# Halo as four fp32 column tiles, x transposed on chip, g_final spread from one row

## The chip, the cores and the metric

The kernel runs on the 8 NeuronCores of one Trainium2 chip. Each core computes 128 of the 1024 tokens by itself; nothing passes between the cores. The time is that of the slowest core in device microseconds, the median of several executions. The profile is one execution, seen from the slowest core (core 0).

## The reference

A decoder block over x (1024 tokens, 1024 features, fp32), followed by a last RMSNorm:

```python
h = rms_norm(x, g_mix); proj = h @ w_in          # cb cc cx q k v gate_c gate_a
conv_y = cb * causal_depthwise_conv(cc * cx, conv_w)      # 3 taps over tokens
attn = sliding_window_sink_attention(rotary(q), rotary(k), v, sinks)   # window 128
merged = sigmoid(gate_c) * (conv_y @ w_conv_out) + sigmoid(gate_a) * (attn @ w_attn_out)
x = x + merged @ w_o
g, up = split(rms_norm(x, g_ffn) @ w_gate_up)    # d_ff 2816
x = x + (silu(g) * up) @ w_down
out = rms_norm(x, g_final)
```

The convolution has three taps, so a core's first two tokens need cc and cx of the last two tokens of the core before. This is the halo.

## The kernel before

**Weights.** All weights come in one stream of 36 chunks (35 of 2 MB and a last one of 1 MB), in the order kv, cc0, cx0, q0, q1, cc1, cx1, cb0, cb1, gc0, gc1, ga0, ga1, co0, ao0, co1, ao1, wo0, wo1, then g, u and d chunks of the FFN. A chunk is 8 tiles of 128 rows by 512 columns. SP loads them into six slots `w_raw` (L278); the load of chunk i waits until TensorE is done with chunk i-6. To compute in fp32 at the rate of fp32r, each chunk is split: ScalarE writes `w_hi` (L667, three slots), VectorE then writes `w_lo = w_raw - w_hi` over `w_raw` in place (L918), both mostly in halves of a chunk. Activations are split in the same way into a_hi, a_lo (own tokens) and b_hi, b_lo.

**TensorE** takes the chunks in stream order. `k8` (L380) makes 24 matmuls of 512 columns for a chunk: a_hi by w_hi, a_lo by w_hi, a_hi by w_lo, for the tiles of one half and then of the other, and runs `between` after the first half. Between the chunks and their halves stand the small products of the attention: `score` (L504, fp32, contraction over 64 rows), `weigh_values` (L524, fp32, 64 output columns), and transposes (`turn`, L438).

**The halo** is in the tensor `halo`, 128 columns wide, of which two columns hold the high and two the low part of the last two tokens of the core before, the rest zeros. For each of cc0, cx0, cc1, cx1, `k8` has a second target, `halo_bank`: 8 matmuls with w_hi and 8 with w_lo, of 512 columns, behind the chunk's own 24. ScalarE copies four rows of the result (`leave_halo`), TensorE transposes them (`turn_halo`, L540), VectorE adds high and low part and multiplies cc by cx (`gate_halo`).

**x** comes twice: features first, in two halves, as the first transfers (h_f), and again in token order (512 KB, L296, behind chunk gc0's load), for the residual sum at L1123. **g_final** comes as 128 equal rows (512 KB, L300) for the last norm.

**Head.** TensorE runs 34 warm-up matmuls on zeros (L447) while the first data come. ScalarE and VectorE split h and the eight eighths of chunk kv. ScalarE also squares h_f (`square_first`, into cb) and hp_f; GpSimd halves the squares three times by adding (L337), and TensorE sums them by matmuls with ones (`sum_squares`, L465) between the halves of cc0. From this come the row norms, and only then can k, v and all later results leave PSUM.

**Order.** Each engine's order is written out by hand; waits are semaphores. On VectorE `split_after(name)` splits the second half of one chunk and the first of the next, and the softmax steps stand between these splits.

Of the kernel before, what the change touches and what calls it, by code (L numbers as in the profile page):

```python
# [15 lines left out]
F32 = mybir.dt.float32  # L16
F32R = mybir.dt.float32r
# [6 lines left out]
P = 128  # L24
D = 1024
# [14 lines left out]
HALO_ROWS = 2 * HALO_TOKENS  # L40
# [31 lines left out]
WARM_UP = 34  # L72


TURNS = ["k", "q0", "q1", "p0", "u0", "p1", "p2", "u1", "p3", "cb0",
# [10 lines left out]
TABLE = {"keep_cur": P, "take_cur": P, "halo_rows": P, "prev_bias": 1, "rope_cos": 2 * ROT,  # L86
# [10 lines left out]
def block_kernel(nc, x_own_d, xt_own_d, xt_prev_d, w_stream, g_final_d, first_table_d, table_d, out_d):  # L97
    with ExitStack() as ctx:
        def sb(name, shape, dt=F32):
            return ctx.enter_context(nc.sbuf_tensor(name, shape, dt))  # L100

        def sem(name):
            return ctx.enter_context(nc.semaphore(name))
# [29 lines left out]
        v = sb("v", [P, 2, KV])  # L133
        scores = [sb(f"scores{i}", [P, GROUP, P]) for i in range(2)]
# [7 lines left out]
        halo = nc.alloc_sbuf_tensor_at("halo", [P, KT, P], F32R, offset=at)  # L142
# [3 lines left out]
        halo_c = tanh_c[0:HALO_ROWS, :].rearrange("p (w n) -> p w n", w=2)  # L146
# [3 lines left out]
        g_final = u_t[:].rearrange("p k t -> p (k t)")[:, 0:D]  # L150
        h_g = q[:].rearrange("p (k t) -> p k t", t=P)
# [7 lines left out]
        keep_cur, take_f, halo_rows, prev_bias, rope_cos, rope_sin, taps, sink = columns(table, TABLE)  # L159
# [10 lines left out]
        halo_lo, halo_sum = (sb(n, [P, KT, HALO_TOKENS]) for n in ("halo_lo", "halo_sum"))  # L170
# [9 lines left out]
        x_loaded = sem("x_loaded")  # L180
# [12 lines left out]
        halo_ready = sem("halo_ready")  # L193
# [15 lines left out]
        halo_turned, halo_half, halo_u = sem("halo_turned"), sem("halo_half"), sem("halo_u")  # L209
# [8 lines left out]

        halo_ps = sum_ps[:, N:N + 8 * HALO_ROWS].rearrange("p (k r) -> p k r", r=HALO_ROWS)

        halo_out = [wide_ps[:, N:2 * N], sum_ps[:, N:2 * N], sum_ps[:, 0:N], sum_ps[:, N:2 * N]]
# [45 lines left out]
        @block.sync  # L267
        def _(sp):
            def load_weights(i, parts=None):
                slot = i % RAW_SLOTS  # L270
                if i >= RAW_SLOTS:

                    sp.wait_ge(chunk_done, i - RAW_SLOTS + 1)
                step = EIGHTHS // LOADS[i]
                for j in range(LOADS[i]) if parts is None else parts:
                    part = eighths_of(i, step * j, step * (j + 1))
                    here = w_stream[i, P * part.start:P * part.stop].rearrange("(p n) -> p n", p=P)
                    sp.dma_start(w_raw[slot][:, part], here).then_inc(part_loaded(i, j)[0], 16)  # L278
# [24 lines left out]

            sp.wait_ge(stored, 32)
# [44 lines left out]
        def _(pe):  # L349
# [3 lines left out]
            HALO = ((halo, 0, 0), (halo, 0, 1))  # L353
# [92 lines left out]
            for _ in range(WARM_UP):  # L446
# [6 lines left out]
            def halo_bank(n, *waits):  # L453
                return halo_out[n], HALO, waits
# [5 lines left out]
            k8("kv", [(kv_ps[1], OWN, ()), (kv_ps[0], PREV, ())], ready=("h0", "prev0"), steps=KT)  # L460
# [8 lines left out]
            k8("cc0", [own_bank("cc0"), halo_bank(0, (halo_ready, 2))], between=sum_squares)  # L469
# [18 lines left out]
            k8("cx0", [own_bank("cx0"), halo_bank(1, (kv_read, 4))], between=turn_keys)  # L488
# [46 lines left out]
            def turn_halo(half):  # L535

                pe.wait_ge(halo_read, 2 * half + 2)
                for w in range(2):
# [16 lines left out]
            k8("cx1", [own_bank("cx1"), halo_bank(3, (halo_u, 1))], between=lambda: turn_probs(0, (q_t_ready, 1)))  # L555
# [36 lines left out]
            k8("co1", [(proj("co1"), CONV, ())])  # L592
# [10 lines left out]
            own_k8("ao1")  # L603
            k4("wo0", 0, "merged0", True, False, between=turn_merged(1))
# [47 lines left out]
        def _(act):  # L652
# [38 lines left out]
            split_h(1)  # L691
            square_first(0, h_f)
            split_high(0, 1)
            split_prev(0)
            split_prev(1)
            square_first(1, hp_f)

            act.wait_ge(setup_done, 3)
            act.wait_ge(split_hi, SPLIT["prev1"])
            copy(halo[:, :, 0:HALO_TOKENS], b_hi[:, :, P - HALO_TOKENS:P].bitcast(F32), halo_ready)  # L700
            split_high(1, 0, 4)
            act.wait_ge(split_lo, SPLIT["prev1"])
            copy(halo[:, :, HALO_TOKENS:HALO_ROWS], b_lo[:, :, P - HALO_TOKENS:P].bitcast(F32), halo_ready)
            split_high(1, 4)
# [37 lines left out]
            def leave_halo(which):  # L742
                if which >= 2:

                    act.wait_ge(halo_turned, 1)
                copy(halo_c[:, which % 2, :], halo_out[which][0:HALO_ROWS, :], halo_read, rstd_halo[0:HALO_ROWS, :])
# [98 lines left out]

            act.wait_ge(chunk_done, AT["co1"] + 1)
# [63 lines left out]
        def _(dve):  # L910
            V = nc.vector

            def split_low(i, first, end):

                part = eighths_of(i, first, end)
                dve.wait_ge(w_hi_ready, split_count(i, end))
                hi, raw, lo = w_hi[i % HI_SLOTS][:, part], w_raw[i % RAW_SLOTS][:, part], w_lo[i % RAW_SLOTS][:, part]
                V.tensor_tensor(lo, raw, hi.bitcast(F32), ALU.subtract).then_inc(w_lo_ready, end - first)  # L918
# [25 lines left out]
            V.memset(halo[:].bitcast(F32), 0.0).then_inc(setup_done, 1)  # L944
# [44 lines left out]
            def gate_halo(half):  # L989

                dve.wait_ge(halo_turned, half + 1)
                if half:
                    dve.wait_ge(halo_u, 1)
                V.tensor_copy(halo_lo[:], halo_ps[:, :, HALO_TOKENS:]).then_inc(halo_half, 1)
                dve.wait_ge(halo_half, 2 * half + 1)
                V.tensor_tensor(halo_sum[:], halo_ps[:, :, 0:HALO_TOKENS], halo_lo[:], ALU.add).then_inc(halo_half, 1)
                dve.wait_ge(halo_half, 2 * half + 2)
                V.tensor_tensor(u_t[:, 4 * half:4 * half + 4, 0:HALO_TOKENS], halo_sum[:, 0:4, :], halo_sum[:, 4:8, :],
                                ALU.mult).then_inc(halo_u, 1)
# [119 lines left out]
            dve.wait_ge(x_loaded, 16)  # L1119
# [74 lines left out]
            dve.wait_ge(final_loaded, 16)  # L1194
# [13 lines left out]
def shape_constants():  # L1208
# [9 lines left out]
    shared = {"ident": np.eye(P, dtype=f32), "keep_cur": (j[:, None] <= j[None, :]).astype(f32),  # L1218
# [91 lines left out]
```

## Time and profile before

| what | us |
|---|---|
| time, median of 3 runs | 256.83 (256.8 to 257.03) |
| the profiled execution's own time | 257.59 |
| its span, core 0 | 255.8 |
| spans of the 8 cores | 254.3 to 255.8 |
| TensorE busy (matmul) | 247.3 |
| VectorE busy | 211.7 |
| ScalarE busy | 184.4 |
| data moved by a core | 77.59 MB, mean 303 GB/s |

The span runs from the first to the last instruction of a core. Matmuls overlap in the pipeline, so their durations overlap too; the chain of waits gives their true pace. Both dies ran at 0.99 or more of TensorE's full clock.

### The profile page before, as it was taken

What the parts mean: (1) busy time and instruction counts of PE and PEld (TensorE: products, weight loads), DVE (VectorE), ACT (ScalarE), POOL (GpSimd) and SP (SyncE); (2) the same over time, 40 slices, a digit from 0 to 9 for tenths busy, and PEclk for the clock granted to TensorE, in tenths of its full rate; (3) what the DMA queues carried; (4) which work ended last, traced back from release to release, by engine and by line L of the source; (5) the groups of instructions that cost most, each with busy time, mean ns of one, the idle gap of its engine ahead of it and who ended that gap; (6) DMA issues with size and microseconds to landing.
All of it is one profiled execution on the core that took longest, in us unless ns stands there. A gap on an engine that the chain in (4) does not pass through costs nothing.

```text
span 255.8 us, 3094 instructions; the slowest of 8 cores (254.3 to 255.8 us)
## 1 busy us (share of the span) xinstructions
PE 247.3 (97%) x1142; PEld 197.4 (77%) x1142; DVE 211.7 (83%) x196; ACT 184.4 (72%) x201; POOL 14.6 (6%) x28
## 2 busy tenths in 40 slices
PE   7989999999999999999999999999999999999990
PEld 6758888787787777778888877888888888887880
DVE  4395499687596999997899988999999959759774
ACT  4538595789877989667976693997967585486913
POOL 0226410041000000000000000000000000000000
PEclk9999999999999999999999999999999999999999
DMA  7999999999999999999999999999999999999102
GB/s 138 285 337 329 322 337 324 352 324 340 322 328 340 318 341 324 328 341 296 300 322 345 337 338 342 329 343 327 338 333 350 327 331 329 331 336 310 61 0 82
DMA packets 12974, 77.59 MB, mean 303 GB/s; under 512 B 1440, under 2 KB 1696, under 8 KB 4256
## 3 DMA queue, kind: packets, MB, share of 16 engines
q1 hardware_dynamic: 12672, 77.06, 91.9%
q10 hardware_dynamic: 288, 0.34, 0.4%
q8 instruction: 9, 0.15, 0.2%
q14 instruction: 5, 0.04, 0.1%
HBM read 76.87 MB, written 0.52 MB: 303 GB/s over the span
## 4 chain that ended last, share of the span: by engine, by line
PE 88%; DVE 5%; DMA 3%; ACT 2%; issue 1%; SPq 0%; DVEq 0%
PE proj_ps L380 45%; PE sum_ps L400 11%; PE wide_ps L380 11%; PE sum_ps L380 8%; PE wide_ps L400 4%; PE turn_ps L438 4%; DMA h_f<-in_xt_own 3%; DVE w_lo L918 3%; PE wide_ps L504 2%; PE sum_ps L524 2%; ACT w_hi L667 1%; DVE x L1187 1%; PE sum_ps L540 0%; ACT cb L686 0%; DVE a_lo L930 0%
## 5 line engine op out<-in xcount | busy, mean ns | idle before, releaser
L918 DVE TENSOR_TENSOR w_lo<-w_raw,w_hi 128x2048 fp32r<-128x2048 f32 (+2 forms) x82 | 162.7, 2022 | 18.4 <-ACT w_hi L667 18.3
L667 ACT ACTIVATE w_hi<-w_raw 128x2048 fp32r<-128x2048 f32 (+1 forms) x80 | 134.0, 1719 | 16.2 <-DMA w_raw<-in_w_stream 12.1
L380 PE MATMUL proj_ps<-w_hi,a_hi 128*128 128x512 f32 x160 | 44.9, 402 | 0.0
L380 PE MATMUL proj_ps<-w_hi,a_lo 128*128 128x512 f32 x160 | 43.1, 391 | 0.0
L380 PE MATMUL proj_ps<-w_lo,a_hi 128*128 128x512 f32 x160 | 42.9, 390 | 0.0
L380 PEld LDWEIGHTS proj_ps<-w_hi,a_lo 128*128 128x128 f32 x160 | 29.9, 188 | 6.7 <-DVE a_lo L930 0.2
L380 PEld LDWEIGHTS proj_ps<-w_lo,a_hi 128*128 128x128 f32 x160 | 30.0, 188 | 6.5 <-DVE w_lo L918 0.2
L380 PEld LDWEIGHTS proj_ps<-w_hi,a_hi 128*128 128x128 f32 x160 | 28.6, 188 | 6.1 <-issue 1.0
L400 PE MATMUL sum_ps<-w_hi,b_hi 128*128 128x512 f32 x44 | 17.2, 391 | 0.0
L400 PE MATMUL sum_ps<-w_hi,b_lo 128*128 128x512 f32 x44 | 17.1, 389 | 0.0
L400 PE MATMUL sum_ps<-w_lo,b_hi 128*128 128x512 f32 x44 | 12.2, 389 | 0.0
L447 PE MATMUL sum_ps<-b_hi 128*128 128x512 f32 x34 | 10.0, 463 | 1.5 <-DVE b_hi L943 1.5
L380 PE MATMUL wide_ps<-w_hi,a_hi 128*128 128x512 f32 x40 | 11.0, 397 | 0.0
L380 PE MATMUL wide_ps<-w_hi,a_lo 128*128 128x512 f32 x40 | 10.7, 390 | 0.0
L380 PE MATMUL wide_ps<-w_lo,a_hi 128*128 128x512 f32 x40 | 10.7, 389 | 0.0
L447 PEld LDWEIGHTS sum_ps<-b_hi 128*128 128x128 f32 x34 | 7.8, 233 | 3.3 <-DVE b_hi L943 1.5
L400 PEld LDWEIGHTS sum_ps<-w_lo,b_hi 128*128 128x128 f32 x44 | 8.3, 188 | 1.7
L400 PEld LDWEIGHTS sum_ps<-w_hi,b_lo 128*128 128x128 f32 x44 | 8.3, 188 | 1.7
L400 PEld LDWEIGHTS sum_ps<-w_hi,b_hi 128*128 128x128 f32 x44 | 8.3, 188 | 1.7
L654 ACT ACTIVATE b_hi<-turn_ps 128x512 fp32r<-128x512 f32 (+1 forms) x8 | 4.5, 566 | 6.8 <-PE turn_ps L438 6.8
L380 PEld LDWEIGHTS wide_ps<-w_hi,a_lo 128*128 128x128 f32 x40 | 7.5, 188 | 1.6
L380 PEld LDWEIGHTS wide_ps<-w_lo,a_hi 128*128 128x128 f32 x40 | 7.5, 188 | 1.6
(162 smaller groups left out, 280.5 us busy)
## 6 DMA issues: line engine op xcount, KB each, us to landing
w_raw<-in_w_stream SPq DMA_DIRECT2D x68, 1024.0 KB, 18.0
w_raw<-in_w_stream SPq DMA_DIRECT2D x12, 256.0 KB, 8.7
h_f<-in_xt_own SPq DMA_DIRECT2D x2, 256.0 KB, 4.9
hp_f<-in_xt_prev SPq DMA_DIRECT2D x2, 256.0 KB, 8.4
x<-in_x_own SPq DMA_DIRECT2D x1, 512.0 KB, 24.9
u_t<-in_g_final SPq DMA_DIRECT2D x1, 512.0 KB, 12.3
out_tokens<-x SPq DMA_DIRECT2D x1, 256.0 KB, 2.3
out_tokens<-x ACTq DMA_DIRECT2D x1, 256.0 KB, 2.6
```

The source lines that it names most:

```text
L380: last = nc.tensor.matmul(out, st[:, k, :], weights[meets_low][:, cols(k)], start=(k == 0 and j == 0), stop=(k == KT - 1 and j == len(pass ...
L400: return nc.tensor.matmul(ps[:, cols(n)], st[:, base + k, :], w[:, at:at + N], start=first, stop=final)
L438: last = nc.tensor.transpose(bank[:, j, :], src, ident)
L447: last = nc.tensor.matmul(sum_ps[:, 0:N], b_hi[:, 0, :], b_hi[:, 0:4, :], start=True, stop=True)
L504: last = nc.tensor.matmul(wide_ps[:, slot * 2 * P:(slot + 1) * 2 * P], q_t[rows, 2 * g + j, :], k_t[rows, g // 2, :, :].rearrange("p a k - ...
L524: last = nc.tensor.matmul(sum_ps[odd * HEAD:(odd + 1) * HEAD, 2 * g * P:2 * (g + 1) * P], v[:, own, kv_head * HEAD:(kv_head + 1) * HEAD], ...
L654: return nc.scalar.activation(dst, src, ACT.Copy, scale=scale).then_inc(done, 1)
L667: nc.scalar.activation(w_hi[i % HI_SLOTS][:, part], w_raw[i % RAW_SLOTS][:, part], ACT.Copy).then_inc(w_hi_ready, step)
L918: V.tensor_tensor(lo, raw, hi.bitcast(F32), ALU.subtract).then_inc(w_lo_ready, end - first)
L1187: V.tensor_tensor(x[:, cols(n)], sum_ps[:, cols(n)], x[:, cols(n)], ALU.add).then_inc(x3_ready, 1)
```

## The change

The halo is computed from the raw fp32 weights and h, in fp32, without a split. Its stationary is 32 columns wide, of which two are the tokens; four tiles of 32 output columns stand side by side, each for its own two of the eight contraction tiles, so the result lies in four groups of 32 partitions. `turn_halo` becomes a matmul with `halo_pick`, which adds the four groups and transposes. As w_lo overwrites w_raw, VectorE's splits of the four chunks wait for the halo matmuls. x in token order is made by transposes of h_f into PSUM and two copies of ScalarE. g_final comes as one row, and TensorE spreads it over the partitions between the halves of co1. The square of h_f stands three eighths of chunk kv later on ScalarE, that of hp_f behind the halo's copy. The warm-ups become 28.

```diff
-WARM_UP = 34
+WARM_UP = 28
 # SP
-                if i == AT["gc0"]:
-                    sp.dma_start(x[:], x_own_d).then_inc(x_loaded, 16)
-                if i == AT["wo0"]:
-                    sp.wait_ge(tap_step, 2 * (TAPS - 1))
-                    sp.dma_start(g_final, g_final_d).then_inc(final_loaded, 16)
+                if i == AT["co1"]:
+                    sp.wait_ge(turned, TURN["p3"])
+                    sp.dma_start(g_row[:], g_final_d).then_inc(final_loaded, 16)
 # TensorE
+            def turn_tokens(half):
+                pe.wait_ge(xt_loaded[half], 16)
+                pe.wait_ge(first_table_loaded, 16)
+                turn(f"x_{half}", [h_f[:, 4 * half + j, :] for j in range(4)])
+            for n in range(WARM_UP):
...
+                if n == WARM_UP // 2 + 4:
+                    turn_tokens(0)
+            def halo_half(name, half):
+                i = AT[name]
+                pe.wait_ge(*part_loaded(i, half))
+                for j in range(4):
+                    rows = slice(HALO_COLS * j, HALO_COLS * (j + 1))
+                    k = 4 * half + j
+                    last = nc.tensor.matmul(halo_out[HALO_OF.index(name)][rows, :], halo[:, k, :],
+                                            w_raw[i % RAW_SLOTS][:, cols(k)], start=(half == 0), stop=(half == 1))
+                last.then_inc(halo_done, 1)
+            k8("kv", ..., between=lambda: turn_tokens(1))
-            k8("cc0", [own_bank("cc0"), halo_bank(0, (halo_ready, 2))], between=sum_squares)
+            halo_half("cc0", 0)
+            halo_half("cc0", 1)
+            own_k8("cc0", between=squares_and_halo)      # sum_squares, halo_half("cx0", 0)
+            halo_half("cx0", 1)
-            k8("cx0", [own_bank("cx0"), halo_bank(1, (kv_read, 4))], between=turn_keys)
+            own_k8("cx0", between=turn_keys)
 # turn_halo, 8 of
-                        last = nc.tensor.transpose(halo_ps[:, w * 4 + j, :], halo_c[:, w, j * P:(j + 1) * P],
-                                                   ident[0:HALO_ROWS, 0:HALO_ROWS])
+                        last = nc.tensor.matmul(halo_ps[:, w * 4 + j, :], halo_c[:, w, j * P:(j + 1) * P], halo_pick,
+                                                start=True, stop=True)
-            own_k8("q1")
+            own_k8("q1", between=halo_cc1)               # both halves of cc1's halo
-            k8("cc1", [own_bank("cc1"), halo_bank(2)], between=lambda: score(0))
+            own_k8("cc1", between=score_and_halo)        # score(0), halo_half("cx1", 0)
+            halo_half("cx1", 1)
-            k8("cx1", [own_bank("cx1"), halo_bank(3, (halo_u, 1))], between=lambda: turn_probs(0, (q_t_ready, 1)))
+            own_k8("cx1", between=lambda: turn_probs(0, (q_t_ready, 1)))
+            def spread_gain():
...
+                for n in range(2):
+                    last = nc.tensor.matmul(wide_ps[:, cols(n)], keep_cur[0:1, :], g_row[0:1, cols(n)],
+                                            start=True, stop=True)
+            k8("co1", [(proj("co1"), CONV, ())], between=spread_gain)
 # ScalarE
             split_high(0, 0, 1)
             split_h(1)
+            split_high(0, 1, 4)
             square_first(0, h_f)
-            split_high(0, 1)
+            split_high(0, 4, 7)
+            for half in range(2):
+                act.wait_ge(turned, TURN[f"x_{half}"])
+                copy(x[:, cols(half)], turn_ps[half][:].rearrange("p k t -> p (k t)"), x_ready)
+            split_high(0, 7)
 # VectorE
+                if STREAM[i] in HALO_OF:
+                    dve.wait_ge(halo_done, 2 * HALO_OF.index(STREAM[i]) + (1 if end <= EIGHTHS // 2 else 2))
             gate_u(0)
-            split_after("cx0")
+            split_low(AT["q1"], 4, 8)
             gate_halo(0)
-            split_after("q0")
+            split_low(AT["cc1"], 0, 4)
+            split_low(AT["cc1"], 4, 8)
+            split_low(AT["cx1"], 0, 4)
+            softmax_start(0)
             split_low(AT["cx1"], 4, 8)
-            softmax_start(0)
             split_low(AT["cb0"], 0, 4)
             softmax_end(0)
```

## Rows read from the trace of the kernel before

**Rows 1.** Engine totals of the page: busy us, share of the span, instructions.

```profile
PE 247.3 (97%) x1142; PEld 197.4 (77%) x1142; DVE 211.7 (83%) x196; ACT 184.4 (72%) x201; POOL 14.6 (6%) x28
```

**Rows 2.** The strips of 40 slices: share of the DMA engines, and GB/s.

```profile
DMA  7999999999999999999999999999999999999102
GB/s 138 285 337 329 322 337 324 352 324 340 322 328 340 318 341 324 328 341 296 300 322 345 337 338 342 329 343 327 338 333 350 327 331 329 331 336 310 61 0 82
```

**Rows 3.** Waits, ScalarE: us in total, times, longest.

```profile
ACT w_hi L667 <- DMA w_raw<-in_w_stream: 12.1, 11, 1.6
```

**Rows 4.** Timeline of VectorE: start, us, line, operation, xcount [idle before <-releaser].

```profile
79.93 0.75 DVE L1005 COPY_PREDICATED scores<-take_cur,wide_ps 128x512 f32<-128x512 uint8 x1 [1.04 <-ACT scores L765]
...
88.29 2.31 DVE L1040 SCALAR_TENSOR_TENSOR h_f<-u_t,table,h_f 128x128 f32<-128x128 f32 x8
...
92.50 4.49 DVE L918 TENSOR_TENSOR w_lo<-w_raw,w_hi 128x2048 fp32r<-128x2048 f32 x2
...
97.31 0.69 DVE L1023 TENSOR_TENSOR scores<-scores,inv_denom 128x512 f32<-128x512 f32 x1
```

**Rows 5.** DMA issues: operands, queue, count, size, us to landing.

```profile
x<-in_x_own SPq DMA_DIRECT2D x1, 512.0 KB, 24.9
u_t<-in_g_final SPq DMA_DIRECT2D x1, 512.0 KB, 12.3
```

**Rows 6.** The chain of waits, head and first halo: start, us, what.

```profile
9.83 0.95 ACT cb L686
...
27.23 0.34 PE wide_ps L465 x4
27.57 2.89 PE proj_ps L380 x12
30.46 3.73 PE wide_ps L380 x16
```

**Rows 7.** The chain of waits, later pieces on TensorE.

```profile
46.80 0.58 PE sum_ps L540 x8
47.39 8.39 PE proj_ps L380 x36
...
58.97 1.06 PE wide_ps L504 x8
...
87.48 1.01 PE sum_ps L524 x8
88.50 2.96 PE proj_ps L380 x12
...
99.02 0.44 PE turn_ps L438 x4
...
110.90 27.25 PE proj_ps L380 x120
```

**Rows 8.** Groups by line and shape, TensorE: busy us, mean ns.

```profile
L380 PE MATMUL proj_ps<-w_hi,a_lo 128*128 128x512 f32 x160 | 43.1, 391 | 0.0
...
L524 PE MATMUL sum_ps<-pt_cur,v 128*64 128x256 f32 x16 | 2.4, 379 | 0.0
```

**Rows 9.** Timeline of TensorE inside one weigh_values.

```profile
87.68 0.39 PE L524 MATMUL sum_ps<-pt_all,v 128*64 128x256 f32 x2
87.89 0.39 PE L524 MATMUL sum_ps<-pt_cur,v 128*64 128x256 f32 x2
```

**Rows 10.** Timelines of VectorE and GpSimd at the head.

```profile
11.33 2.51 DVE L918 TENSOR_TENSOR w_lo<-w_raw,w_hi 128x512 fp32r<-128x512 f32 x2 [2.17 <-ACT w_hi L667]
14.63 2.49 DVE L918 TENSOR_TENSOR w_lo<-w_raw,w_hi 128x512 fp32r<-128x512 f32 x4
...
10.86 3.30 POOL L337 TENSOR_TENSOR cb<-cb 128x512 f32<-128x512 f32 x3 [10.02 <-ACT cb L686]
```

**Rows 11.** Timeline of ScalarE from the first norm on.

```profile
27.61 0.26 ACT L707 ACTIVATE rms<-wide_ps,eps 128x2 f32<-128x2 f32 x1 [2.34 <-PE wide_ps L465]
...
29.99 5.53 ACT L667 ACTIVATE w_hi<-w_raw 128x2048 fp32r<-128x2048 f32 x3
```

More of the change, by code:

```diff
@@ L192, in block_kernel @@
         gained = sem("gained")
-        halo_ready = sem("halo_ready")
+        halo_ready, halo_done = sem("halo_ready"), sem("halo_done")
         ones_ready, first_squared, square_sums, mean_ready = (sem(n) for n in (
@@ L217, in block_kernel @@
         kv_ps = {1: sum_ps[:, 0:N], 0: sum_ps[:, N:2 * N]}
-        halo_ps = sum_ps[:, N:N + 8 * HALO_ROWS].rearrange("p (k r) -> p k r", r=HALO_ROWS)
-        halo_out = [wide_ps[:, N:2 * N], sum_ps[:, N:2 * N], sum_ps[:, 0:N], sum_ps[:, N:2 * N]]
+        halo_ps = sum_ps[:, N:N + 8 * HALO_TOKENS].rearrange("p (k r) -> p k r", r=HALO_TOKENS)
+        halo_out = [wide_ps[:, N:2 * N], turn_ps[1][:].rearrange("p k t -> p (k t)"), sum_ps[:, 0:N], sum_ps[:, N:2 * N]]
+        HALO_OF = ["cc0", "cx0", "cc1", "cx1"]
         def proj(name):
@@ L451, in own_bank @@
                 return proj(name), OWN, ()
-            def halo_bank(n, *waits):
-                return halo_out[n], HALO, waits
+            def halo_half(name, half):
[7 more added lines that the diff above has]
+                last.then_inc(halo_done, 1)
             def own_k8(name, **how):
                 k8(name, [own_bank(name)], **how)
-            k8("kv", [(kv_ps[1], OWN, ()), (kv_ps[0], PREV, ())], ready=("h0", "prev0"), steps=KT)
+            k8("kv", [(kv_ps[1], OWN, ()), (kv_ps[0], PREV, ())], ready=("h0", "prev0"), steps=KT,
+               between=lambda: turn_tokens(1))
             def sum_squares():
@@ L467, in sum_squares, with squares_and_halo @@
                 last.then_inc(mean_ready, 1)
-            k8("cc0", [own_bank("cc0"), halo_bank(0, (halo_ready, 2))], between=sum_squares)
+            pe.wait_ge(halo_ready, 1)
+            halo_half("cc0", 0)
+            halo_half("cc0", 1)
+            def squares_and_halo():
+                sum_squares()
+                halo_half("cx0", 0)
+            own_k8("cc0", between=squares_and_halo)
+            halo_half("cx0", 1)
             pe.wait_ge(table_loaded, 16)
@@ L547, in _, with halo_cc1, score_and_halo @@
             pe.wait_ge(u_ready, 1)
-            own_k8("q1")
+            def halo_cc1():
+                pe.wait_ge(kv_read, 4)
+                halo_half("cc1", 0)
+                halo_half("cc1", 1)
+            own_k8("q1", between=halo_cc1)
+            pe.wait_ge(halo_read, 2)
             turn_queries(0)
             pe.wait_ge(q_read, 1)
-            k8("cc1", [own_bank("cc1"), halo_bank(2)], between=lambda: score(0))
+            def score_and_halo():
+                score(0)
+                pe.wait_ge(halo_u, 1)
+                halo_half("cx1", 0)
+            own_k8("cc1", between=score_and_halo)
+            halo_half("cx1", 1)
             turn_queries(1)
@@ L591, in _ @@
             pe.wait_ge(conv_gated, 1)
-            k8("co1", [(proj("co1"), CONV, ())])
+            def spread_gain():
+                pe.wait_ge(final_loaded, 16)
+                pe.wait_ge(prev_copied, GROUP)
+                pe.wait_ge(scores_merged, GROUP)
+                for n in range(2):
+                    last = nc.tensor.matmul(wide_ps[:, cols(n)], keep_cur[0:1, :], g_row[0:1, cols(n)],
+                                            start=True, stop=True)
+                last.then_inc(gain_spread, 1)
+            k8("co1", [(proj("co1"), CONV, ())], between=spread_gain)
             def turn_merged(half):
@@ L691, in _ @@
             split_h(1)
+            split_high(0, 1, 4)
             square_first(0, h_f)
-            split_high(0, 1)
+            split_high(0, 4, 7)
[3 more added lines that the diff above has]
+            split_high(0, 7)
             split_prev(0)
             split_prev(1)
+            act.wait_ge(setup_done, 3)
+            copy(halo[:, :, 0:HALO_TOKENS], hp_g[:, :, P - HALO_TOKENS:P], halo_ready)
             square_first(1, hp_f)
[L698 to L704, printed above, removed]
+            split_high(1)
             act.wait_ge(mean_ready, 1)
@@ L742, in leave_halo @@
             def leave_halo(which):
+                act.wait_ge(halo_done, 2 * which + 2)
                 if which >= 2:
                     act.wait_ge(halo_turned, 1)
-                copy(halo_c[:, which % 2, :], halo_out[which][0:HALO_ROWS, :], halo_read, rstd_halo[0:HALO_ROWS, :])
+                copy(halo_c[:, which % 2, :], halo_out[which], halo_read, rstd_halo[:])
             act.wait_ge(chunk_done, AT["cc0"] + 1)
@@ L844, in _ @@
             split_high(AT["ao0"] + AHEAD)
+            act.wait_ge(tap_step, 2 * (TAPS - 1))
+            act.wait_ge(gain_spread, 1)
+            copy(g_final, wide_ps[:], final_ready)
             act.wait_ge(chunk_done, AT["co1"] + 1)
@@ L1217, in shape_constants @@
     halo_rows[P - HALO_TOKENS + j % HALO_TOKENS, j] = 1.0
-    shared = {"ident": np.eye(P, dtype=f32), "keep_cur": (j[:, None] <= j[None, :]).astype(f32),
+    halo_pick = np.zeros((P, HALO_TOKENS), f32)
+    for t in range(HALO_TOKENS):
+        halo_pick[t::HALO_COLS, t] = 1.0
+    shared = {"halo_pick": halo_pick, "ident": np.eye(P, dtype=f32), "keep_cur": (j[:, None] <= j[None, :]).astype(f32),
               "take_cur": (j[None, :] <= j[:, None]).astype(f32), "halo_rows": halo_rows}
@@ L1287 @@
     tokens = np.concatenate([np.zeros((P, D), np.float32), arr(x)[0]], 0)
-    shared = {"w_stream": by_parts(stream), "g_final": rows(arr(g_final))}
+    shared = {"w_stream": by_parts(stream), "g_final": np.ascontiguousarray(arr(g_final).reshape(1, -1))}
     small = {"gains": np.concatenate([by_tile(g_mix), by_tile(g_ffn)], 1), "conv_w": by_tile(conv_w),
@@ L1306 @@
     out = nc.dram_tensor("out_tokens", (P, D), F32, kind="ExternalOutput").ap()
-    block_kernel(nc, *(aps["in_" + n] for n in ("x_own", "xt_own", "xt_prev", "w_stream", "g_final", "first_table", "table")), out)
+    block_kernel(nc, *(aps["in_" + n] for n in ("xt_own", "xt_prev", "w_stream", "g_final", "first_table", "table")), out)
     r = run_bass_kernel_spmd(nc, in_maps, core_ids=list(range(CORES)))
```

44 lines of the change are left out of this document (22 added, 22 removed).

## The prediction

> **What bounds the kernel now.** I read the engine totals first, then the strips, the chain of waits, and last the timelines around what the diff touches. TensorE is busy for 97% of the span [rows 1], and the chain of waits stays on it from 15.4 us to 224 us but for 0.8 us. The DMA strip stands at 9 in all slices up to the tail [rows 2], so the weight stream runs close to its own limit at the same time. Yet nothing in the chain after 15 us is a transfer. ScalarE waits 12.1 us for weights [rows 3], all of it but 1.2 us after 187 us, and TensorE never inherits it: its last piece is gapless. So a microsecond counts only if it leaves TensorE's own queue, or if another engine makes TensorE wait. Around the halo, VectorE runs beside it almost without a gap from 79.93 to 98.0 us [rows 4]; that is the cover I worry about.
>
> **Transfers.** x (512 KB) and g_final (512 KB) leave [rows 5]; a 4 KB row comes. At 330 GB/s (strip) that is about 3 us less stream. It takes 3 us off the waits of [rows 3], which lie beside TensorE. I price it at 0; the other end, if TensorE did wait for the last chunks, is -3 us. SP's new wait (on p3's turn, ahead of the row and of every load behind co1's) costs 0: SP issues co1's load only when gc0 is done, and p3 is turned in the middle of gc0.
>
> **The halo product, TensorE.** Removed: four groups of 16 matmuls of 3.73 us each [rows 6], 14.92 us. Added: per weight chunk 8 fp32 matmuls of 32 output columns and 512 moving columns, in two halves of four column tiles. An fp32 matmul is two instructions: the trace shows 8 for the four of a weigh_values, 1.01 us [rows 7]. What is one worth? Its modelled duration for 256 columns (379 ns) is that of an fp32r one of 512 (391 ns) [rows 8], so a column costs twice as much: about 0.21 us for 256, 0.43 us for 512. And two that write different column halves start together: x2 at 87.68, x2 at 87.89 [rows 9], a pair each 0.21 us. So two tiles run fully side by side. Four are not in this trace. The near end is full overlap: a half is two rounds of 0.43 = 0.86 us, eight halves 6.9 us. The far end is two at a time, as shown: 13.8 us. I take full overlap, since from one to two tiles the trace shows no loss at all.
>
> The Trainium skill, "TensorE: Matmul & The Clock Gate", Measured speedup vs the span model, has four row tiles at 3.07x and three column tiles at 2.38x, less than their number. By 3.07x the halves would cost an estimated 8.9 us, not 6.9, and the end would be at 258.4. The trace agrees with the loss only as an entry cost: weigh_values as a whole is 1.7 times as fast as eight in a row.
>
> Entering and leaving a tiled group costs too: 1.01 + 2.96 us, less four pairs (0.86) and twelve plain matmuls (2.72), is 0.39 us [rows 7]; plain ones are 27.25/120 = 0.227 us each [rows 7]. Some 0.1 of it is the second weight load, which the longer streams cover. There are six visits (cc0 with both halves, cx0 twice, cc1 with both, cx1 twice), three of them beside another special group: 6 x 0.3 = 1.8 us (from 1.0 to 2.4). Halo product: -14.9 + 6.9 + 1.8 = **-6.2 us**.
>
> **turn_halo.** Before: 8 transposes, 0.58 us, and 0.22 behind them (8.39 for 36 plain) [rows 7], 0.8 each. After: 8 fp32 matmuls of a 128x128 stationary with two moving columns, 16 instructions. The nearest are the ones-matmuls: 4 in 0.34 us with 0.17 behind (2.89 against 2.72) [rows 6]; their steady spacing is the weight load, about 0.11. So 1.85 us (from 16 x 0.0725 = 1.2 at the transposes' pace to 16 x 0.127 = 2.0). Twice: **+2.1 us** (+0.8 to +2.5).
>
> **g_final.** Two fp32 matmuls of one row and 512 columns, same row tile, so nothing overlaps: 4 x 0.43 + 0.3 = **+2.0 us** between the halves of co1. There TensorE is gapless (27.25 us for 120) [rows 7], nothing hides it. Bounds: 0.9 us (4 at 0.227) to 2.1. The copy to SBUF (about 1.1 us on ScalarE) falls in its idle time near 131 to 138 us: 0.
>
> **x.** Eight transposes, 0.44 us a group [rows 7]. Group 0 stands in the warm-ups, which lose six matmuls; group 1 in kv, where TensorE waits for VectorE's w_lo anyway: 0 (0.4 if that cover is gone). Two ScalarE copies of 0.6 us stand before the last eighth of kv's split, which VectorE doesn't want before 17.6 us; ScalarE was idle there: 0.
>
> **Squares later at the head.** cb's square (0.95 us) stands in the chain ahead of the w_hi split [rows 6]; now three eighths go first. VectorE's first w_lo moves from 11.33 to about 10.45. But GpSimd's sums (3.30 us) [rows 10] now start at 12.5 and slow VectorE there as they did before, where two w_lo took 2.51 us against 0.61 each later [rows 10]; it keeps the same 1.5 us loss or a little more. Gain **-0.6 us** at the end of kv (from 0 to -0.9).
>
> **Waits that the change adds.** (1) w_lo overwrites w_raw, so the splits of four chunks now wait for halo_done. cc0's first w_lo moves from 23.46 to about 25; it is needed at 27.4. (2) sum_squares now stands behind two halo halves: mean_ready from 27.4 to about 28.9. Everything ScalarE does from there (rms, 4 k and v copies, then 3 w_hi in 5.53 us [rows 11]) moves by 1.3, and its copy of cx0's halo, which turn_halo(0) wants, comes at about 42.9. TensorE is there at 46.80 - 0.6 - 7.5 (two groups gone) + 3.4 (four halves) + 0.9 (three visits) = 43.0: 0, but with nothing to spare. (3) VectorE stands idle until halo_done 7 (cx1's first half, behind score(0)). score(0) ended at 60.03 [rows 7]; - 0.6 - 7.5 + 6 x 0.86 + 1.2 + 1.05 (turn_halo) gives 59.4, and the half 1.0: 60.4. Then it has one queue without a gap: w_lo 2.25, softmax_start 1.85, w_lo, w_lo 4.5, softmax_end(0) 1.1 [rows 4] = 9.7, so probabilities 0 at 70.1. TensorE comes to turn_probs(0) at 60.4 + 2.7 + 1.2 + 0.4 + 1.3 + 2.7 = 68.7: +1.3 with the semaphore. (4) The queue goes on: softmax_start(1) 1.85, two w_lo 4.4, softmax_end and mask 1.7, gate_u 0.65, so that softmax_start(2) begins at about 78.7, against 79.93 before [rows 4]. From there it is the queue of before less 0.2 (a smaller gate_halo): softmax_end(3), which ended at 98.0 (97.31 + 0.69) [rows 4], ends at 96.6. TensorE's transposes of p3 went at 99.02 [rows 7] and could go, by its own work and (3), at about 95.6; they go at 96.6.
>
> So up to p3 TensorE's own balance is -0.6 - 6.2 + 2.1 = -4.7 us, the wait of (3) leaves -3.4, and (4) leaves **-2.4**. Behind p3 VectorE is far enough ahead: gc0's second w_lo half, first of the pair at 92.50, is ready at 94.8 [rows 4] and wanted at about 101. So nothing more is lost, and the spread adds 2.0. Sum: **-0.4 us**. Against the profiled execution, 257.6 us (span 255.8 and 1.8 around it), 257.2; the median of the runs is 0.8 below it, 256.83, so **256.4 us**. A measurement of this kernel can tell about 0.2%, 0.5 us, from no change.
>
> **Rivals.**
> A. Cover is better than I walk it: the VectorE queue ends 1.3 us sooner (visits at 0.2, GpSimd disturbing less), or turn_halo runs at the transposes' pace. For it: each price above is at the dear end of close rows. Against it: VectorE has no gap from 79.93 on. About -2.3 us: 254.5. Chance 0.23.
> B. Four tiles don't stream fully side by side. For it: this trace has two at most, and each of the four reads 128 partitions of fp32 of its own. At three quarters efficiency 8 x 0.26 = +2.1, 258.5; at two at a time +6.9, 263.3. It decides once a half takes over 0.92 us. Against it: the pair costs nothing. Chance 0.17 (0.12 and 0.05). The rule of the Trainium skill ("TensorE: Matmul & The Clock Gate", Measured speedup vs the span model) would give nearly the first of these two.
> C. The queue behind halo_done decides: VectorE, held until cx1's halo, comes late to softmax 0 to 3, as each late microsecond before halo_done 7 passes to p3 one to one. If that point is at 62.2, not 60.4 (the ScalarE queue ahead of turn_halo(0) longer by the x copies and mean_ready, and TensorE waiting there), p3 is transposed at 98.4 and the end is 258.2, slower than before. It turns from gain to loss at 60.8. For it: all four halo chunks hold VectorE now. Against it: by the walk ScalarE's copy is just in time, and softmax_start(0), between the held splits, waits for nothing. Chance 0.15.
> D. The change lays nothing on the path: the stream is the bound and 1 MB less gives -3, 253.8. Against it: no transfer in the chain. Chance 0.03.
> Forecast: 0.42, with 255.4 to 257.4.
>
> **Numbers.** Faster by over 0.2%: half of the forecast's case, A and D, less a little: 0.43. Within 0.2%: 0.21. Slower: B, most of C and a tail of the forecast's case: 0.36. The range 253.6 to 259.6 leaves out the far end of B and small tails.
>
> **What would show it.** In the chain after, each halo half of 8 instructions should stand for 0.86 to 1.0 us (1.7 says B); turn_halo for 1.8 with 16; the g_final piece 1.7 with 4 between two of co1; turn_probs(0) and (3) released by VectorE's scores, with gaps of about a microsecond; chunk kv over at 23.9. VectorE should idle before cx1's w_lo and have none from there to p3. If TensorE has no gap at p0 and p3, (3) and (4) are wrong; if a chunk's w_lo releases it, a wait I called covered was not.

## The result, and the profile after

The changed kernel takes 258.24 us (six runs, 257.79 to 258.63), the kernel before 256.92 beside it: ratio 1.0049, interval 1.0039 to 1.006. It is slower by 1.3 us, where -0.4 had been forecast. The profiled execution took 258.2 us with a span of 256.4.

The first view is the span and mean granted TensorE clock of each core, after:

```profile
core 0: 255.6 us, clock 0.996
core 1: 255.6 us, clock 0.997
core 2: 256.2 us, clock 0.990
...
core 5: 256.4 us, clock 0.989
```

Before, every core stood at 0.993 or more. Cores 2 and 5 are now at 0.99, and they are the two slowest; core 0 is at 255.6, and its 255.8 before was the slowest of the eight. Over the six executions 15 of 48 core readings are at 0.988 to 0.991, with a mean span of 256.3 us, and 33 are above, with 255.05, which is the mean of the eight cores before (255.04). In each execution a core at 0.99 is the last. So the time to explain is that of these cores. A core that kept the full clock is called undisturbed below, and where the cores of a run differ, the mean span of each group is given. Windows around the middle of co1, first core 5, then core 0 (us, then busy us and instructions by engine, PEclk, DMA share, GB/s):

```profile
131.00:135.00 4.00, 4.00 (x14) 2.16 (x13) 3.97 (x4) 3.08 (x3) 0.00 (x0) 0.98 0.98 344
135.00:138.00 3.00, 3.00 (x8) 2.33 (x8) 2.84 (x2) 0.41 (x1) 0.00 (x0) 0.50 1.03 358
138.00:141.00 3.00, 3.00 (x16) 2.42 (x16) 1.71 (x3) 1.66 (x2) 0.00 (x0) 0.96 0.92 309
```

```profile
131.00:135.00 4.00, 4.00 (x14) 2.16 (x13) 3.96 (x4) 3.08 (x3) 0.00 (x0) 1.00 1.01 344
135.00:138.00 3.00, 3.00 (x17) 2.49 (x16) 3.00 (x2) 0.79 (x1) 0.00 (x0) 1.00 1.01 341
138.00:141.00 3.00, 3.00 (x15) 2.44 (x14) 3.00 (x4) 2.85 (x3) 0.00 (x0) 1.00 1.02 358
```

Up to 135 the two are alike. Then core 5 has 8 matmuls begun in 3 us and core 0 has 17: its granted clock is 0.50, 1.2 GHz, for 3.4 us. The timeline of TensorE on core 5 says what stood ahead:

```profile
131.30 1.07 PE L380 MATMUL proj_ps<-w_lo,b_hi 128*128 128x512 f32 x4
132.30 1.98 PE L638 MATMUL wide_ps<-g_row,table 1*128 1x512 f32 x4
134.21 1.56 PE L380 MATMUL proj_ps<-w_hi,b_hi 128*128 128x512 f32 x4
135.57 1.91 PE L380 MATMUL proj_ps<-w_hi,b_lo 128*128 128x512 f32 x4
```

The fall comes at 134.8 us, about half a microsecond behind the spread (L638). Four plain matmuls that take 1.07 us take 1.91 behind it.

The rest of the profile is best read on core 0, which was not disturbed. In it, p0 to p3 are the softmax probabilities of the four groups of heads, which TensorE transposes (`turn_probs`), and merged0 is the first half of the merged branches, transposed ahead of wo0. The chain of waits of core 0 (start, us, what):

```profile
17.35 6.13 PE sum_ps L380 x25
23.48 1.85 PE wide_ps L467 x16
25.34 2.99 PE proj_ps L380 x12
28.32 0.34 PE wide_ps L481 x4
28.66 1.00 PE turn_ps L467 x8
...
42.85 1.68 PE sum_ps L568 x16
...
90.56 4.48 DVE w_lo L977 x2
...
95.37 0.70 DVE scores L1080
...
96.12 0.66 PE turn_ps L438 x4
```

The halo product (L467) stands there with 1.85 us for both halves of cc0 and 1.00 for a half with its way in and out, where [rows 6] had 3.73 in one piece; turn_halo (L568) with 1.68, where [rows 7] had 0.58; and p3 is turned at 96.12, where [rows 7] had 99.02. From 55.7 us until then the chain runs over VectorE. From core 0's waits (us in total, times, longest):

```profile
PE turn_ps L438 <- DVE scores L1080: 2.0, 2, 1.1
...
ACT w_hi L718 <- DMA w_raw<-in_w_stream: 1.6, 4, 0.5
```

And from VectorE's timeline on core 0 (start, us, idle before):

```profile
60.29 2.29 DVE L977 TENSOR_TENSOR w_lo<-w_raw,w_hi 128x2048 fp32r<-128x2048 f32 x1 [4.60 <-issue]
```

The two announced waits, at p0 and p3, are there with 2.0 us in all. VectorE stood for 4.6 us until cx1's first halo half was done, and has no gap from there to p3. ScalarE's wait for weights fell from the 12.1 us of [rows 3] to 1.6, and no gain came of it.

### The profile page after: what moved, and what is told of

It reads as the page before. It is cut to its first block, busy times and chain, and to the rows that moved or that the text cites. A ratio compares the mean times of both kernels' runs of the same rounds, so it can differ in the third digit from the quotient of the medians.

```text
span 256.4 us, 3146 instructions; the slowest of 8 cores (254.7 to 256.4 us)
## 1 busy us (share of the span) xinstructions
PE 246.3 (96%) x1164; PEld 190.1 (74%) x1164; DVE 209.6 (82%) x194; ACT 185.1 (72%) x203; POOL 11.8 (5%) x28
## 4 chain that ended last, share of the span: by engine, by line
PE 73%; DVE 16%; issue 4%; DMA 3%; ACT 2%; SPq 1%; DVEq 0%; ACTq 0%
PE proj_ps L380 37%; PE sum_ps L400 11%; PE wide_ps L380 10%; DVE w_lo L977 9%; PE wide_ps L400 4%; PE turn_ps L438 3%; DMA w_raw<-in_w_stream 3%; PE sum_ps L380 2%; ACT w_hi L718 1%; PE sum_ps L467 1%; DVE row_max L1064 1%; DVE scores L1062 1%; PE sum_ps L549 1%; PE turn_ps L467 1%; DVE h_f L1097 1%
## 5 line engine op out<-in xcount | busy, mean ns | idle before, releaser
L989 DVE TENSOR_TENSOR b_lo<-turn_ps,b_hi 128x512 fp32r<-128x512 f32 (+1 forms) x8 | 5.2, 654 | 7.3 <-ACT b_hi L705 7.3
L452 PE MATMUL sum_ps<-b_hi 128*128 128x512 f32 x28 | 8.6, 470 | 1.5 <-DVE b_hi L1002 1.5
L929 ACT ACTIVATE silu_pair<-proj_ps,rstd 128x512 f32<-128x512 f32 x3 | 2.1, 690 | 9.8 <-PE proj_ps L380 9.8
L825 ACT ACTIVATE scores<-scores,neg_max 128x128 f32<-128x128 f32 x16 | 6.2, 395 | 3.5 <-DVE sink_arg L1070 3.5
```

The source lines that it names most:

```text
L825: nc.scalar.activation(scores[g % 2][:, t, :], scores[g % 2][:, t, :], ACT.Exp, bias=neg_max[:, at], scale=SCALE, accum_out=exp_sum[:, at] ...
L989: V.tensor_tensor(dst, whole, hi.bitcast(F32), ALU.subtract).then_inc(split_lo, 1)
```

## The experiments

Times are those of the slowest core. The mean span of the undisturbed cores of the kernel before is 254.7 us beside most variants, 255.2 beside turn_halo alone and its two neighbours, and 255.0 beside the last three kernels.

**The spread alone, and its two rivals.** The kernel before with nothing but the spread, its copy and the small DMA:

```
+    def spread_gain():  # between the halves of co1
+        for n in range(2):
+            nc.tensor.matmul(wide_ps[:, cols(n)], keep_cur[0:1, :], g_row[0:1, cols(n)], ...)
```

> The kernel before with only the spread of g_final added (row by DMA, spread on TensorE in co1, copy on ScalarE), nothing else of the change. Theory 1: TensorE's piece of 1.9 us there, clock at 0.989 on some cores in nearly every run, 256.9 + 1.9 + 1.3 = 260.1 us. If the clock only falls together with the rest of the change: 258.8. If ScalarE or VectorE hide the spread: 256.9.

260.33 us, ratio 1.013 (1.0117 to 1.0144): +3.3 us, of which the 22 undisturbed core readings show 2.1 (256.87), and the 10 others, at a clock of 0.99, 3.5. On a second chip, beside two variants:

> The kernel before with the spread as the change has it, beside its two variants on the same chip. By its first timing 260.3 us (+3.3 us), 0.5 for 3.4 us behind the spread on one to three cores. If this chip never shows the 0.5, it runs in 259.0 us and the two variants cannot be told apart from it here.

260.22 us, 1.0127; again 10 of 32 readings disturbed. Its cores:

```profile
core 2: 258.4 us, clock 0.990
core 3: 256.2 us, clock 0.997
core 4: 258.0 us, clock 0.990
```

The same two products over all 128 rows (the factor that they leave is then not g_final):

```
-    nc.tensor.matmul(wide_ps[:, cols(n)], keep_cur[0:1, :], g_row[0:1, cols(n)], ...)
+    nc.tensor.matmul(wide_ps[:, cols(n)], keep_cur[:, :], cb[:, cols(n)], ...)
```

> The kernel before with the two spread products in their place, but over 128 rows instead of one (the factor at the end is then not g_final). Theory 1 (the product with one used row of the array is what lets the granted clock fall to 0.5 right behind it): the products themselves stay, 1.9 us, no core shows 0.5 behind them, 258.7 to 259.0 us, 1.3 us under the kernel with the one-row products. Rival (any fp32 product of 1.9 us there does it, or the copy and the wait behind it): 0.5 for 3.4 us on one to three cores as there, 260.1 us.

259.11 us, 1.0078 (1.0063 to 1.0093). No core of 32 readings at 0.99. TensorE's timeline on core 1:

```profile
134.05 1.88 PE L599 MATMUL wide_ps<-cb,table 128*128 128x512 f32 x4
135.37 1.48 PE L382 MATMUL proj_ps<-w_hi,b_hi 128*128 128x512 f32 x4
```

The piece is as long as the one-row piece, as busy, and the full clock stands behind it. And the one-row products apart, one in ao0 and one in co1:

> The kernel before with the spread's two one-row products apart: the first between the halves of ao0, the second between those of co1, some 6 us later. Theory 1a (the fall needs the whole 1.9 us of it in one piece): no core at 0.5 behind either, 258.7 to 259.0 us. Theory 1b (each one-row product does it by itself): 0.5 behind one or both, on as many cores or more, 260.1 us or above.

```profile
128.99 1.12 PE L596 MATMUL wide_ps<-g_row,table 1*128 1x512 f32 x2
...
135.71 1.12 PE L596 MATMUL wide_ps<-g_row,table 1*128 1x512 f32 x2
```

259.82 us, 1.0105 (1.009 to 1.012), again no reading of 32 at 0.99. The forecast of 258.7 to 259.0 was too low, as every core stands at 257.4: a second way in and out costs 0.5 us. So at this place, at the full clock, the fall came only behind one-row products in one unbroken piece of 1.9 us. TensorE is busy throughout in all three kernels. What picks the cores that fall, 10 of 32 and again 10 of 32, stays open.

**x and the squares alone.** The kernel before with x transposed on chip, 28 warm-ups and the later squares:

> The kernel before with the x part alone: x by transposes in warm-up and kv and two copies, 28 warm-ups, the square of h_f three eighths later; halo and g_final as before. By my sum 256.9 - 0.6 (head) + 0 = 256.3. If the x part costs on TensorE, 256.8 to 257.3. If the x part or the shorter warm-up brings the clock of 0.8125, 273 us or more in most executions.

257.14 us for 257.13, ratio 1.0004 (0.9994 to 1.0013). In the profiled executions TensorE's last matmul begins at 248.15 (mean of the eight cores) against 248.78: the 0.6 us of the head came and held for 240 us. But behind it 6.8 us pass to the end of the span, not 6.3. The engines take the same 3.2 us there on core 1 of either kernel (last matmul at 248.47 and 247.95, last store issued at 251.69 and 251.18); the difference is the last store of the output, before and then here:

```profile
out_tokens<-x ACTq DMA_DIRECT2D x1, 256.0 KB, 2.9
```

```profile
out_tokens<-x ACTq DMA_DIRECT2D x1, 256.0 KB, 3.4
```

The tail differs from core to core: 6.1 to 6.5 us in the kernel before, 6.1 to 7.0 here and with the spread alone. Whether x's edit makes it longer stays open; it is 6.4 us after the change and 6.6 in the fastest version below.

**The change without the spread.** g_final by its DMA as before, the rest as changed:

```
-    sp.dma_start(g_row[:], g_final_d)    # and spread_gain, copy
+    sp.dma_start(g_final, g_final_d)
```

> The changed kernel with g_final loaded by DMA as 128 rows, as before the change; no spread on TensorE. Theory 1 (the spread costs its own 1.9 us on every core, and on the cores where the granted clock falls to 0.5 behind it another 1.6 us): all cores at 0.993 or more, no stretch at half clock behind co1's first half, and a time of 258.24 - 1.9 - 1.3 = 255.0 us, that is 1.8 under the kernel before. Theory 2 (the clock falls there for another reason, such as TensorE's waits at p0 and p3 earlier in the kernel): cores at 0.989 remain and the time is 258.24 - 1.9 = 256.3. Theory 3 (512 KB less in the stream was worth something): over 255.5 with cores at full clock.

275.12 us, ratio 1.0702, with a clock that nobody had expected. On six cores of the profiled execution the granted clock stood at 0.81 for 160 us, from 48.9 us on cores 0 to 3 and from 83.8 on 4 and 5. The eight readings at the full clock have 252.99 us, 1.75 under before: that is the halo's and the head's part of the change. Together with +2.1 of the spread it gives +0.35; the undisturbed cores of the changed kernel, 255.05, stand 0.3 above the 254.7 of these chips and level with the 255.04 of the profiled execution. Again on another chip:

> e1 once more, beside the changed kernel itself: the only difference is the spread of g_final. Where both run at full clock, 3.2 us less than the changed kernel (1.9 of TensorE's work and 1.3 of clock), 255.0. If the spread protects the clock: this one at 275 and the changed kernel at 258 on the same chip.

275.88, all at 0.81. And without x:

> The kernel before with the halo part alone: four column tiles in fp32, halo_pick, the held splits and the order of VectorE; x and g_final by DMA, 34 warm-ups, no transposes of h_f, squares as in the change. Tiles as the cause: most executions with 0.8125 on one or more dies and 273 to 276 us, and on the cores without it spans near 253.5 (1.8 under before's 255.1). Tiles not the cause: all cores at 0.993 or more and a time of 254.6 to 255.2.

275.32 us; the two readings at the full clock have 252.35, 0.6 less than with x and the later squares. The changed kernel itself on that chip:

> The changed kernel as it is, beside the next three. If the halo tiles are what brings the granted clock of 0.8125 for some 160 us (seen in e1, e2 and e4, which all have them, from 48 us or later), it shows here too, in most executions, with 275 to 277 us. If the spread of g_final on its place keeps it away, as it is missing in the first profile of this kernel, all cores are at 0.989 or more and the time is 258.2 again. If it belongs to the chip that ran, both are possible, and the next three rows decide.

278.45 us, at 0.81 from 48.5 on cores 0 to 3, while in the six runs of the result it never was. And the changed kernel with the spread over 128 rows:

> The changed kernel with the same two fp32 matmuls at the same place, but with a contraction over 128 rows (stationary keep_cur whole, moving cb's two halves) in place of one row; what is put in g_final's place is then another number, so the last factor of the output is not g_final. Same four instructions of 0.43 us. Theory 1 in its narrow form (the clock falls because only one of 128 rows of the array works for 1.9 us): no core at 0.989, time 258.24 - 1.3 = 256.9. Rival (it falls because fp32 products or the change of tile mode stand there, whatever the rows): cores at 0.989 as before, 258.2.

277.21 us. In the profiled execution of the run just above, at 0.81, the one-row spread has 0.5 behind it for 3.4 us on six of the eight cores (0.56 over 147 to 150 on core 0); here, with 128 rows, no core has it there.

**The queue of VectorE.** cx1's halo products directly behind q1, so that its split waits for them no more:

```
+    halo_half("cx1", 0)      # ahead of turn_queries(0)
+    halo_half("cx1", 1)
-    # score_and_halo: score(0), halo_half("cx1", 0) in cc1, the second behind it
 # VectorE
+    split_low(AT["cx1"], 4, 8)
     softmax_start(0)
-    split_low(AT["cx1"], 4, 8)
```

> As e1, and both halo halves of cx1 stand right behind q1, before the transposes of the queries, so that VectorE can split cx1 before softmax_start(0) instead of waiting for halo_done 7 and 8. Theory of the queue (VectorE's gapless queue from halo_done 7 sets p0 and p3): the wait of TensorE at p0 goes, that at p3 shrinks by 2 us or more, and the time is 2.0 to 3.0 below e1, 252.0 to 253.0. Rival (ScalarE's exponentials or TensorE's own work set p0 and p3): less than 0.5 below e1. Rival (the weight stream takes over at the tail): 253.0 to 254.5 with new waits of ScalarE for weights in the last 30 us.

274.76 us at 0.81; the 20 readings at the full clock have 252.06, 0.9 less than without the edit. Waits of TensorE, on core 6 of either kernel, without and with it:

```profile
PE turn_ps L438 <- DVE scores L1076: 2.0, 2, 1.1
```

```profile
PE turn_ps L438 <- DVE scores L1076: 1.4, 1, 1.4
```

The wait at p0 is gone and the one at p3 stays; the time had been expected to fall by 2.0 to 3.0 us. VectorE's queue now waits for ScalarE instead, on core 6, and behind this row its longest idle time up to p3 is 0.5:

```profile
59.02 2.29 DVE L973 TENSOR_TENSOR w_lo<-w_raw,w_hi 128x2048 fp32r<-128x2048 f32 x1 [1.59 <-ACT w_hi L717]
```

So of the 2.3 us that steps (3) and (4) put on this queue 0.9 came back with the hold behind halo_done; that the hold alone makes the wait at p3 is not shown.

**What brings the 0.81.** Four kernels change the small pieces on TensorE one at a time. turn_halo alone, in the kernel before:

```
-    nc.tensor.transpose(halo_ps[:, ...], halo_c[...], ident[0:4, 0:4])
+    nc.tensor.matmul(halo_ps[:, ...], halo_c[...], halo_pick, ...)
```

> The kernel before with turn_halo by halo_pick alone (16 fp32 instructions of two columns instead of 8 transposes, at the same two places); halo product, x and g_final as before. Theory P: 0.8125 on most dies, 273 us or more. Theory T: clock at 0.99, 256.9 + 2.1 = 259.0 us.

280.83 us, at 0.81 from 51.6 to 51.9 on six cores; the full-clock readings show 256.7 for 255.2, +1.5 to the forecast's +2.1. The chain of core 0, and its windows:

```profile
45.59 1.68 PE sum_ps L540 x16
```

```profile
48.00:51.00 3.00, 3.00 (x15) 2.49 (x14) 2.70 (x4) 0.86 (x2) 0.09 (x1) 1.00 1.02 314
52.00:100.00 48.00, 48.00 (x213) 37.95 (x211) 34.62 (x51) 34.98 (x60) 2.13 (x5) 0.79 0.92 301
```

The 0.79 holds a stretch of 3.4 us at 0.5, and it is not behind a one-row product. It stands on cores 0 and 6, behind the second turn_halo. From core 0, TensorE's timeline and a window:

```profile
86.64 2.18 PE L540 MATMUL sum_ps<-table,tanh_c 128*128 128x2 f32 x16
88.67 1.09 PE L438 MATMUL turn_ps<-first_table,scores 128*128 128x128 f32 x4
```

```profile
88.70:92.10 3.40, 3.40 (x11) 2.85 (x12) 3.30 (x8) 2.23 (x9) 0.00 (x0) 0.50 0.94 323
```

The 128-row kernel above has the same, from 80.3 us on core 1 and from 83.1 on core 2. All of these cores were at 0.81 already. So the half clock stands behind more than one kind of piece, and the finding on the spread holds for its own place.

The changed halo with turn_halo as transposes of four rows (it leaves three quarters of the halo's sum out):

> f2 (the halo part alone, which ran at 0.8125 of the clock on nearly all dies, from 48.5 or 84 us on) with turn_halo as it was before the change: 8 transposes of four rows instead of 16 instructions with halo_pick. It reads only the first of the four tiles, so three quarters of the halo's sum are left out of the output. Theory P (halo_pick's matmuls, which end 4 to 5 us before each drop, bring the low clock): all cores at 0.99 or more, and 255 less 2.1, 253 to 254 us. Theory T (the four tiles of fp32 side by side bring it): 0.8125 again, 273 us or more.

273.82 us, at 0.81 on all cores, now from 73.1 to 73.8, behind the wait at p0 (1.15 us, over at 69.25). And with the halo product in one column tile:

> g1 with the halo product in fp32 but in one column tile, its eight contraction tiles one after the other; nothing of the result is left out. It has four times the streaming time, 4 x 6.9 us against 4 x 1.7: about 253.5 + 20.6 = 274 us at full clock, which the granted clock tells from a low one. Theory T in the form that the overlap of four brings the low clock: 0.99 here, 0.8125 in g1. Theory T in the form that fp32 from w_raw or the held splits bring it: 0.8125 in both. Theory P: 0.99 in both.

294.06 us, at 0.81 from 34.5 to 35.0. Its chain, still at the full clock there:

```profile
23.72 6.99 PE wide_ps L467 x16
```

Then turn_halo's eight products one by one between dense matmuls, on top of the early cx1 and g_final by DMA:

```
-    own_k8("q0", between=lambda: turn_halo(0))
+    own_k8("q0", beside=turn_halo(0))   # one product behind each of its next matmuls
```

> The changed kernel with g_final by its DMA, cx1's halo products behind q1, and turn_halo's eight small products put one by one between the dense matmuls of the second half of q0 (and of cb0) instead of in one piece. Theory 3 (the granted clock of 0.81 follows a stretch of 1.6 us or more in which every core's TensorE does small products or waits, the first of them turn_halo): the 0.81 does not begin at 48 us on any core, and the kernel runs in 252.0 to 253.5 us, under both; what small stretches are left (turn_halo's second, the wait at p3) may still bring it later on some runs. Rival (the 0.81 comes from what the halo products do before, or from the denser work behind them): 0.81 from about 48 us again, 274 to 276 us, with undisturbed cores at 251.5 us.

254.51 us for 257.03, ratio 0.9895 (0.9878 to 0.9911), every core at 0.992 or more: faster than both kernels. It lies above the 252.0 to 253.5 that had been expected, which fit the cores' spans (mean 252.2) and not the time. Was it the edit or the chip? Both versions on one other chip:

> The kernel with cx1's halo products behind q1 and g_final by DMA, turn_halo in one piece, once more beside the version with the products apart. Theory 3: 0.81 from 48 us on most cores, 273 to 276 us, on this chip as on the first. If it runs in 254 us here, the 0.81 goes by the chip and taking the piece apart showed nothing.

> The best version so far (cx1's halo products behind q1, g_final by DMA, turn_halo's products apart) once more, on another chip, beside the same kernel with turn_halo in one piece. Theory 3: full clock, 254.2 to 254.8 us, 0.990 of the kernel before. Rival (its first timing fell on a chip that never goes to 0.81): 0.81 here too.

275.15 and 275.48 us. Windows of core 2 in the first, then windows and TensorE's timeline of core 0 in the second:

```profile
50.00:75.00 25.00, 25.00 (x121) 16.70 (x120) 18.67 (x20) 19.25 (x27) 3.54 (x4) 0.81 1.00 334
76.00:98.00 22.00, 22.00 (x112) 16.91 (x111) 21.48 (x39) 17.13 (x39) 0.00 (x0) 0.81 1.01 325
```

```profile
50.00:75.00 25.00, 25.00 (x141) 17.09 (x141) 20.45 (x21) 20.76 (x35) 3.56 (x4) 1.00 0.99 335
76.00:98.00 22.00, 20.82 (x116) 15.92 (x116) 21.55 (x37) 20.42 (x41) 0.00 (x0) 1.00 0.99 335
102.00:120.00 18.00, 18.00 (x75) 14.32 (x74) 15.19 (x14) 10.43 (x9) 0.00 (x0) 0.81 0.98 306
```

```profile
95.07 0.66 PE L440 MATMUL turn_ps<-first_table,scores 128*128 128x128 f32 x4 [1.18 <-DVE scores L1076]
```

In the profiled execution of the first, six cores are at 0.81 from 49.0 to 49.3 us and two from 15. In that of the second none is until 99.8; then six are, behind the wait at p3, and cores 2 and 3 keep the full clock with 252.3 and 253.4 us. So it was both: the fall at 49 us went with the edit, and on this chip another took its place, which the chip before had not shown, though its cores wait 1.2 us at p3 too. The same edit in the changed kernel itself:

> The changed kernel in all but one thing: turn_halo's eight small products go one by one between the dense matmuls of q0's (cb0's) second half. Theory 3: no core at 0.81 from 48 us; it runs at about the time of the change, 257.5 to 258.5 us, with the half clock behind the spread on some cores; the waits at p0 and p3 and the spread are still there, so a 0.81 from about 73 us on some cores would still fit it. Rival: 0.81 from 48 us, 274 to 279 us.

279.1 us; no fall at 48, four cores at 0.81 from 74.9 to 75.4, behind the wait at p0; cores 6 and 7 already from 15. So, those at 15 us aside, each fall in these profiled executions follows 4 to 5 us behind a piece in which TensorE waits or does small products, and where one was taken away, the next brought it. The edits speak for it: the fall at 48 to 49 us went with two edits of turn_halo, and where the wait at p0 is gone no core falls at 75. But chips and executions differ, and the kernel with the spread alone has such a piece without a fall, so this cause is argued and not shown. What stays open: why the spread's 1.9 us never brought it in the eight runs of the spread alone, why the six runs of the result never show it, and what the fall at 15 us follows. A version without the wait at p3 wasn't tried.

The Trainium skill, "TensorE: Matmul & The Clock Gate", Part 1, tells of a peak-current limiter that takes the whole die to 13/16 of the clock once three of its cores run dense matmuls. The trace agrees with the level, 0.81, but not with the die: in the version with the products apart, cores 0 and 1 have it and cores 2 and 3 of the same die don't, and the kernel before, as dense, fell below the full clock for long in only 2 of its 43 executions beside the variants.

## Why the prediction was wrong

- **The step that failed: g_final, +2.0 us.** Its 1.9 us on TensorE were right (+2.1 by the undisturbed cores of the spread alone, +2.2 between p3 and merged0 in the change: 41.35 us for 39.13). Mis-sized is the term, by what it costs the slowest core: the half clock behind it adds 1.3 us there, and a third of all core readings have it, at least one in each of the 14 executions. Alone it measured +3.3. No rival had it: no product with one used partition was in the trace of before, and I bounded its price by its duration alone.
- **Halo product, -6.2 us:** right in each row it announced. Sixteen instructions in 1.85 us are 0.116 each; in one column tile 6.99/16 = 0.437. So four tiles run 3.8 times as fast as one, rival B falls, and the 0.43 us worked out for one fp32 instruction of 512 columns stands. The half was announced with 0.86 to 1.0 and has 1.00. The 3.07x that the prediction quotes from the Trainium skill, "TensorE: Matmul & The Clock Gate", Measured speedup vs the span model, would have made it an estimated 2.3 for 16 (6.99/3.07); the measurement decides.
- **turn_halo, +2.1:** 1.68 to 1.85 us with 16 instructions, as announced; alone it measured +1.5.
- **Waits at p0 and p3:** both there, 2.0 us together on core 0, both released by VectorE's scores, and VectorE's queue without a gap between. p3 is turned 2.2 us earlier (mean of the eight cores, 95.84 for 98.05), forecast 2.4, and 96.12 on core 0 for 96.6.
- **Head, -0.6:** the second term that failed. On core 0 kv is over at 23.48 for 23.9 forecast; over the eight cores it ends 0.4 us earlier than before (23.1 for 23.5), and before the change they lie 1.4 us apart there. In the experiment TensorE's 0.6 us held to its last matmul, but the time did not move: 0.0.
- **x and the transfers, 0:** nothing speaks for a gain. Alone, with the head's edit, the time is unchanged; ScalarE's wait for weights fell by 10.5 us, not 3.
- **A slip in rival B:** three quarters of full efficiency makes a half 1.15 us, so 8 x 0.29 = +2.3 us, not 2.1. Nothing else hangs on it.

Up to the spread the sum was off by 0.2 us at p3 (2.2 for 2.4, between two profiled executions) and by 0.65 in the span without the spread (1.75 for 2.4). With the spread the undisturbed cores miss by 0.4 to 0.75. The rest of the miss of 1.7 us, 1.0 to 1.3, is the clock.

## What to carry to other kernels

Price a piece for TensorE by what it does to the granted clock as well as by its duration, on the slowest of all cores: here 1.9 us of products with one used row cost 3.3. Broadcasting a row by a matmul is not free where TensorE is the bound; a 512 KB transfer under a stream that nobody waits for was. And keep small products apart from each other, between dense ones: here that, the early halo and the row by DMA made 254.51 us beside 257.03, though on one of two chips only; on the other the 0.81 made 275.48.

## What the runs showed of the hardware

- TensorE, busy throughout, was still followed by 0.5 of the clock for 3.4 us behind 1.9 us of fp32 products with one used row: 20 of 64 core readings. With 128 rows or in two pieces it was none of 64. At 0.81 of the clock the same 0.5 also stood behind 16 small products with 128 rows (2.18 us) and the transposes after them.
- Four fp32 products in the four 32-column tiles: 1.85 us for 16 instructions, against 6.99 in one tile.
- 0.81 of the clock for some 160 us, on pairs of cores (0 and 1, 2 and 3, ...), costs those cores 20 to 22 us of 255, against the undisturbed cores of the same kernel. Taking turn_halo apart moved where it begins. Whether it came differed between chips for the same kernel: in none of six executions of the change on one, in all four on another.
- A wait for weights of 12.1 us on ScalarE was worth nothing, also when it went.
